# Matmuls on ones in TensorE's waits, the routing gather dealt out, and key projections moved around the compression

### What does this kernel compute?

```python
def hier_moe(x, wg, bg, we, be, w1, w3, w2):
    ...
    pg = jax.nn.softmax((xt @ wg + bg).astype(jnp.float32), axis=-1)
    g_top = jnp.argmax(pg, axis=-1)
    ...
    top_v, top_i = lax.top_k(pe, MOE_TOPK)
    ...
    for e in range(MOE_EXPERTS):
        hid = jax.nn.silu(xt @ w1[e]) * (xt @ w3[e])
        y = y + gate[:, e:e + 1] * (hid @ w2[e])
    return y.reshape(b, s, dm)

def nsa_mixer(x, w_in, w_phi_k, w_phi_v, cmp_pos, w_o):
    ...
    q, kc, vc, ks, vs, kw, vw, gl = jnp.split(x @ w_in, cuts, axis=-1)
    ...
    def compress(a, w_phi):
        blocks = a[:, cmp_idx] + cmp_pos[:, None, :]
        blocks = jnp.swapaxes(blocks, 2, 3).reshape(b, n_cmp, g, NSA_CMP_LEN * d)
        return blocks @ w_phi

    k_cmp, v_cmp = compress(kc, w_phi_k), compress(vc, w_phi_v)
    ...

def reference(x, ...):
    for i in range(DEPTH):
        y = mla_mixer(...) if i == 0 else nsa_mixer(...)
        x = layer_norm(DN_ALPHA * x + y, ln1_g[i], ln1_b[i])
        y = hier_moe(x, moe_wg[i], moe_bg[i], moe_we[i], moe_be[i], moe_w1[i], moe_w3[i], moe_w2[i])
        x = layer_norm(DN_ALPHA * x + y, ln2_g[i], ln2_b[i])
    return x
```

### What was edited?

Five things are done. (1) `keep_clock` runs 128x128 matmuls on a tile of ones, whose results nothing reads: 9 before the first product, 8 between the second tile's logits and its list positions in each layer, and 13 in the norm between the layers. GpSimd sets the ones first of all for that. (2) The gather of the first tile is split: two quarters at once, then one behind the second tile's transposes and one behind its router product; it uses banks 6 and 7 in turn, and the alpha x products go to other places in the order. (3) VectorE and ScalarE load three (ScalarE two) of the register values that address the list places before the second tile's routing ends, not after it. (4) The selected keys are projected before the compression and the local keys right behind it; VectorE pads the local keys before the compressed softmax. (5) Each compression step is two matmuls of 64 columns of weights on 64 moving columns, in place of one with 128 on 128.

```diff
@@ -81,6 +81,9 @@
 OWN = 6
 SLOT = 4096
 NB = 512
+WARM_UP = 9
+ROUTE_FILL = 8
+NORM_FILL = 13
 
 
 C_ID = 0
@@ -160,7 +163,7 @@
         for n, b in (("logitsT", 0), ("logits", 1), ("list", 0), ("place", 1)):
             plan.add(f"{n}{l}0", b)
         for q in range(4):
-            plan.add(f"gather{l}0{q}", 4 + q)
+            plan.add(f"gather{l}0{q}", 6 + q % 2)
         for n, b in (("logitsT", 0), ("logits", 3), ("list", 2), ("place", 1)):
             plan.add(f"{n}{l}1", b)
         for q, b in enumerate((0, 3, 2, 1)):
@@ -195,8 +198,8 @@
         plan.add(n, b)
     for q in range(4):
         plan.add(f"nq{q}", 4 + q)
-    for n, b in (("kc", 2), ("vc", 3), ("cmp", 4), ("ks", 5), ("vrep", 6), ("cs", 7),
-                 ("kw", 4), ("vs", 6), ("pcT", 7)):
+    for n, b in (("kc", 2), ("vc", 3), ("ks", 5), ("cmp", 4), ("kw", 2), ("vrep", 6), ("cs", 7),
+                 ("vs", 6), ("pcT", 7)):
         plan.add(n, b)
     for h in range(H):
         plan.add(f"near{h}", h % 2)
@@ -389,7 +392,7 @@
         n_pt = [n_pt_all[:, i * 6 * P:(i + 1) * 6 * P] for i in range(PROB_BUFS)]
         streams_f = n_pt_all[:, 0:2 * G * S]
         n_bias = [n.take(3 * P) for _ in range(2)]
-        cmp_f = n.take(2 * G * CMP_PAD)
+        cmp_f = n.take(G * CMP_PAD)
         n_const = n.take(C_END - C_CB)
         cmp_bias = n_const[:, 0:C_VIS - C_CB].rearrange("p (t h n) -> p t h n", t=NT, h=H)
         any_visible = n_const[:, C_VIS - C_CB:C_DIST - C_CB]
@@ -451,7 +454,7 @@
         rms_loaded, router_loaded = sem("rms_loaded"), sem("router_loaded")
         ln_loaded = [sem("first_norm_loaded"), sem("second_norm_loaded")]
         nsa_loaded = sem("nsa_tables_loaded")
-        consts_set = sem("consts_set")
+        consts_set, ones_set = sem("consts_set"), sem("ones_set")
         dve_step = sem("dve_step")
         var_ready, rstd_ready = sem("variance_ready"), sem("rstd_ready")
         x_ready = sem("x_ready")
@@ -697,10 +700,10 @@
 
         @block.gpsimd
         def _(pool):
+            pool.memset(ones[:, :], 1.0).then_inc(ones_set, 1)
             pool.dma_start(rms_gain, a["rms_gain"]).then_inc(rms_loaded, 16)
             pool.memset(le8[:, :, EPG:], -HUGE).then_inc(consts_set, 1)
             pool.memset(neg_half, -0.5).then_inc(consts_set, 1)
-            pool.memset(ones[:, :], 1.0).then_inc(consts_set, 1)
             pool.wait_ge(w_in_loaded[0], 16)
             pool.dma_start(const[:, :], a["const"][:, 0:C_KEPT]).then_inc(const_loaded, 16)
             pool.dma_start(m_const, a["const"][:, C_MASK:C_MLA_END]).then_inc(const_loaded, 16)
@@ -709,7 +712,7 @@
                 pool.dma_start(router_w[:, :], a["router_w"][l]).then_inc(router_loaded, 16)
                 pool.dma_start(router_b, a["router_b"][l:l + 1, :].to_broadcast([P, NR])).then_inc(router_loaded, 16)
 
-            pool.wait_ge(consts_set, 3)
+            pool.wait_ge(consts_set, 2)
 
             def inverse_root(k, out, in_):
 
@@ -759,6 +762,10 @@
 
         @block.tensor
         def _(pe):
+            def keep_clock(count, b):
+                for _ in range(count):
+                    pe.matmul(bank[b][:, 0:P], ones[:, :], ones[:, :], start=True, stop=True)
+
             def tile_transposes(name, k, t):
 
                 normed(pe, k, t)
@@ -834,10 +841,10 @@
                     pe.matmul(bk(nm)[:, 0:NE], ones[:, :], member[:, 0, :], start=False, stop=True)
                 fill(pe.matmul(bk(nm)[:, NE:3 * NE], ones[:, :], member_before[:, t, :], start=True, stop=True), nm)
 
-            def gather(l, t):
+            def gather(l, t, quarters=range(4)):
 
                 pe.wait_ge(pick_ready, NT * l + t + 1)
-                for q in range(4):
+                for q in quarters:
                     nm = f"gather{l}{t}{q}"
                     may_fill(pe, nm)
                     for k in (2 * q, 2 * q + 1):
@@ -856,21 +863,24 @@
                 project(kind, 1, 1, (2,))
                 tile_logits(l, 0)
                 project(kind, 1, 1, (3, 4, 5))
-                pe.wait_ge(consts_set, 3)
+                pe.wait_ge(ones_set, 1)
                 list_positions(l, 0)
                 project(kind, 1, 1, (6, 7))
 
             def experts(l, xname):
                 expert_positions(l, 0)
-                gather(l, 0)
+                gather(l, 0, (0, 1))
+                alpha_x(l, 0)
                 tile_transposes(xname, 2 * l, 1)
-                alpha_x(l, 0, (0,))
+                gather(l, 0, (2,))
                 routed_tile_logitsT(l, xname, 1)
-                alpha_x(l, 0, (1,))
+                gather(l, 0, (3,))
                 tile_logits(l, 1)
-                alpha_x(l, 1)
+                alpha_x(l, 1, (0,))
+                keep_clock(ROUTE_FILL, 0)
                 list_positions(l, 1)
                 expert_positions(l, 1)
+                alpha_x(l, 1, (1,))
                 gather(l, 1)
 
                 def two_experts(out, src, names, chunks, cols_all, cols, parts=()):
@@ -981,6 +991,8 @@
                 pe.nop()
 
 
+            pe.wait_ge(ones_set, 1)
+            keep_clock(WARM_UP, 7)
             for k in range(KD):
                 for i, (k0, _) in enumerate(PIECES):
                     if k == k0:
@@ -1077,6 +1089,7 @@
             rest_of_tokens(0)
 
 
+            keep_clock(NORM_FILL, 0)
             tile_transposes("x2T", 1, 0)
 
             def columns_T(out, w, c0):
@@ -1112,6 +1125,9 @@
                 for half in range(2):
                     bank_of_columns(f"nq{2 * c + half}" if c < 2 else ("kc", "vc")[half], w, 2 * half * P)
 
+            loaded(pe, "nsa_s")
+            w_s = view("nsa_s", NSA_COLS, KD)
+            bank_of_columns("ks", w_s, 0)
             pe.wait_ge(phi_loaded, 16)
             phi = view("nsa_phi_kw", P, CMP_STRIDE)
             drained(pe, "kc")
@@ -1119,12 +1135,12 @@
             pe.wait_ge(pos_placed, 1)
             may_fill(pe, "cmp")
             for r in range(CMP_STRIDE):
-                ins = pe.matmul(bk("cmp")[:, 0:2 * G * CMP_PAD], phi[:, r, :], streams_f[:, r::CMP_STRIDE],
-                                start=(r == 0), stop=(r == CMP_STRIDE - 1))
+                for w in range(2):
+                    ins = pe.matmul(bk("cmp")[HD * w:HD * (w + 1), 0:G * CMP_PAD], phi[:, r, HD * w:HD * (w + 1)],
+                                    streams[:, w, :, r::CMP_STRIDE], start=(r == 0), stop=(r == CMP_STRIDE - 1))
             fill(ins, "cmp")
-            loaded(pe, "nsa_s")
-            w_s = view("nsa_s", NSA_COLS, KD)
-            bank_of_columns("ks", w_s, 0)
+            loaded(pe, "nsa_phi_kw")
+            bank_of_columns("kw", view("nsa_phi_kw", KVC, KD, off=SLOT // 2), 0)
 
             pe.wait_ge(cmp_kv_ready, 1)
             may_fill(pe, "vrep")
@@ -1142,8 +1158,6 @@
                     ins = pe.matmul(bk("cs")[:, c0:c0 + 2 * CMP_PAD], nqT[:, i, t * P:(t + 1) * P], kbd[:, i // 2, :],
                                     start=True, stop=True)
             fill(ins, "cs")
-            loaded(pe, "nsa_phi_kw")
-            bank_of_columns("kw", view("nsa_phi_kw", KVC, KD, off=SLOT // 2), 0)
             def nsa_scores(h):
 
                 i, x = divmod(h, 2)
@@ -1244,18 +1258,25 @@
                 for s in range(2):
                     xT_copy(xname, s)
                 router_copy(l, 0)
-                for q in range(4):
+                def gathered(q):
+
                     nm = f"gather{l}0{q}"
                     filled(act, nm)
                     drain(copy(xs[:, 2 * q:2 * q + 2, 0:S], bk(nm)[:, :].rearrange("p (k s) -> p k s", k=2)), nm)
+
+                gathered(0)
+                gathered(1)
                 xT_copy(xname, 2)
+                gathered(2)
                 router_copy(l, 1)
+                gathered(3)
 
                 for q in range(4):
                     drained(act, f"gather{l}0{q}")
                 copy(xe[:, 0, :, 0:CAP], xs[:, :, 0:CAP]).then_inc(first_tile_in[0], 1)
+                drained(act, f"place{l}0")
+                kept = [act.value_load(starts[0:1, 2 * NE + x:2 * NE + x + 1], min_val=0, max_val=CAP) for x in range(2)]
                 drained(act, f"place{l}1")
-                kept = [act.value_load(starts[0:1, 2 * NE + x:2 * NE + x + 1], min_val=0, max_val=CAP) for x in range(2)]
                 at = act.value_load(starts[0:1, NE + 1:NE + 2], min_val=0, max_val=P)
                 for x in range(2):
                     act.wait_ge(first_tile_in[x], l + 1)
@@ -1558,9 +1579,13 @@
                 layer_norm(2 * l, 1)
                 places(l, 0)
                 xT_copy(xname, 3)
+                drained(dve, f"place{l}0")
+                kept = [dve.value_load(starts[0:1, 2 * NE + x:2 * NE + x + 1], min_val=0, max_val=CAP) for x in range(2)]
+                at0 = dve.value_load(starts[0:1, 1:2], min_val=0, max_val=P)
                 route(l, 1)
                 picks(l, 1)
                 places(l, 1)
+                return kept, at0
 
```

(22 more changed lines are left out.)

### Where does the old version spend its time?

One profiled execution on the slowest core, in us unless ns is written; L12 is line 12 of the kernel. 1 busy time (PEld: TensorE's weight loads), 2 busy tenths in 40 slices (PEclk: granted clock), 3 DMA queues, 4 the chain that ended last, 5 costly groups with the idle time before them and its releaser, 6 DMA issues.

```text
span 768.5 us, 8698 instructions
## 1 busy us (share of the span) xinstructions
PE 717.7 (93%) x3206; PEld 356.6 (46%) x3206; DVE 231.5 (30%) x787; ACT 150.9 (20%) x409; POOL 40.0 (5%) x53
## 2 busy tenths in 40 slices
PE   7998998999999987997998999999899999997995
PEld 4447645433333332334887966646433333332331
DVE  0247536321101110104001479735521111110104
ACT  0228602211101110100101158602211001110100
POOL 1200000000000000002200034100000000000000
PEclk9999999999999999998999999999999999999998
DMA  8993056699999999999954050054699999999992
GB/s 326 411 382 111 1 220 240 246 394 432 428 427 427 431 426 428 426 357 390 388 175 170 10 209 2 1 219 151 265 406 432 426 430 428 425 432 426 428 372 86
DMA packets 30907, 237.84 MB, mean 309 GB/s; under 512 B 2416, under 2 KB 4768, under 8 KB 18192
## 3 DMA queue, kind: packets, MB, share of 16 engines
q1 hardware_dynamic: 29568, 232.86, 74.6%
q0 software_dynamic: 1296, 4.40, 1.5%
HBM read 236.20 MB, written 1.05 MB: 309 GB/s over the span
## 4 chain that ended last, share of the span: by engine, by line
PE 74%; DMA 12%; DVE 10%; issue 2%; ACT 1%; DVEq 0%; SPq 0%; ACTq 0%
PE bank L888 36%; DMA weight_slots<-in_moe_w 11%; PE bank L1085 7%; PE bank L791 7%; PE bank L907 6%; PE bank L1028 4%; PE bank L996 3%; DVE work L1419 2%; DVE work L1837 2%; PE bank L1103 1%; PE bank L938 1%; PE bank L1122 1%; PE bank L1158 1%; DVE x_tok L1451 1%; PE bank L1071 1%
## 5 line engine op out<-in xcount | busy, mean ns | idle before, releaser
L888 PE MATMUL bank<-weight_slots,work 128*64 128x512 f32 x1056 | 295.4, 597 | 10.8 <-DMA weight_slots<-in_moe_w 9.4
L888 PE MATMUL bank<-work 128*64 128x512 f32 x480 | 169.1, 594 | 4.0 <-DMA weight_slots<-in_moe_w 2.9
L888 PEld LDWEIGHTS bank<-weight_slots,work 128*64 128x64 f32 x1056 | 95.2, 138 | 158.0 <-issue 155.7
L1226 ACT ACTIVATE work<-bank 128x512 f32<-128x512 f32 (+6 forms) x120 | 53.6, 476 | 270.3 <-PE bank L943 154.3
L888 PEld LDWEIGHTS bank<-work 128*64 128x64 f32 x480 | 52.0, 137 | 77.3 <-issue 75.7
L1643 DVE TENSOR_TENSOR work<-work,bank 128x512 f32<-128x512 f32 x16 | 11.0, 688 | 223.0 <-PE bank L888 223.0
L907 PE MATMUL bank<-work 128*128 128x512 f32 x128 | 61.2, 605 | 0.0
L791 PE MATMUL bank<-weight_slots,work 128*128 128x512 f32 x128 | 59.0, 601 | 0.0
L1085 PE MATMUL bank<-xT,weight_slots 128*128 128x256 f32 x256 | 55.8, 379 | 0.0
L1085 PEld LDWEIGHTS bank<-xT,weight_slots 128*128 128x128 f32 x256 | 48.6, 190 | 6.6
L1291 ACT ACTIVATE work<-bank 128x512 f32<-128x512 f32 x16 | 9.6, 597 | 140.5 <-PE bank L888 140.5
(11 more groups left out here) (185 smaller groups left out, 606.5 us busy)
## 6 DMA issues: line engine op xcount, KB each, us to landing
weight_slots<-in_moe_w SPq DMA_DIRECT2D x58, 2048.0 KB, 21.5
work<-in_moe_w SPq DMA_DIRECT2D x30, 2048.0 KB, 22.1
weight_slots<-in_moe_w SPq DMA_DIRECT2D x16, 1024.0 KB, 11.3
weight_slots<-in_nsa_w_in SPq DMA_DIRECT2D x4, 2048.0 KB, 19.5
weight_slots<-in_mla_w_o SPq DMA_DIRECT2D x2, 2048.0 KB, 31.1
weight_slots<-in_nsa_w_o SPq DMA_DIRECT2D x2, 2048.0 KB, 11.7
weight_slots<-in_mla_w_kvb SPq DMA_DIRECT2D x1, 2048.0 KB, 19.6
work<-in_ln POOLq DMA_DIRECT2D x4, 512.0 KB, 11.3
```

The costliest lines, as they stand in the source:

```text
L888: ins = pe.matmul(out[CAP * x:CAP * (x + 1), :], src(x, k), ws[x][:, k, cols], start=(k == 0), stop=(k == chunks - 1))
L1226: return act.activation(out, in_, ACT.Copy)
```

### What were the times without the change?

| | |
|---|---|
| time, median of 3 | 773.59 us (771.82 to 777.36) |
| the profiled execution's own time | 770.74 us |
| its span | 768.5 us |
| TensorE matmul busy | 717.7 us, 93% of the span |
| VectorE busy | 231.5 us, 30% |
| ScalarE busy | 150.9 us, 20% |
| GpSimd busy | 40.0 us, 5% |
| mean granted TensorE clock | 0.988 |
| moved by DMA | 237.84 MB, mean 309 GB/s |
| chain that ended last | PE 74%, DMA 12%, DVE 10%, issue 2%, ACT 1% |

### What happened to the run time?

New time over old: 0.9849, so faster.

| | before | after |
|---|---|---|
| time, median | 772.88 us (771.82 to 777.36, 4 runs) | 761.62 us (760.64 to 762.73, 4 runs) |
| ratio | | 0.9849, 95% interval 0.9818 to 0.9881 |
| the profiled execution's own time | 770.74 us | 760.85 us |
| its span | 768.5 us | 758.8 us |
| mean granted TensorE clock | 0.988 | 0.994 |

The changed kernel is 1.5% faster: 11.3 us between the medians, 9.7 us between the spans of the two profiled executions. The granted clock is TensorE's clock as a share of its full speed: 1.00 is 2.4 GHz and 0.50 is 1.2 GHz.

What follows compares the result with a forecast made beforehand. Where the change acts, TensorE or a short VectorE-to-TensorE chain was taken to bound, not the weight stream. Gains 2.7 + 2.5 + 1.5 + 1.1 + 0.3 + 1.0 less 0.6 made 8.5 us: 765.0 us predicted, range 760.5 to 769.5.

Steps and rivals of the forecast that it cites:

- The norm between the layers: Wait at 353 to 356 us, then clock 0.50: filling it returns 2.4 us at the first value product, 2.7 us in all.
- The transposes ahead of it: Transposes at the norm between the layers: about 0.5 us of the 2.7 us come back with the wait filled.
- The wait ahead of the compression: TensorE's 2.54 us wait for the shifted streams, filled by 7 us of selected-key work: gain 2.5 us.
- The compression: 7.21 us for 32 instructions; in two halves possibly side by side, between half of that and all: gain 1.5 us.
- The first routing: Layer 0's gather, 5.34 us partly at clock 0.54, takes 4.2 at full clock: gain 1.1 us, less 0.3 for dealt quarters.
- the dealt gather delays the second tile's logits: Gather quarters between the second tile's transposes and its logits cost about 0.3 us in each layer.
- The second routing: Layer 1: gather not cold, so only earlier register loads help, 0.3 us, against about 0.3 us lost to gather quarters.
- The start: First 64 instructions take 20 us, about 1.5 us over later pace; warm-up fits into the 5.18 us wait: gain 1 us.
- An earlier first pair ends the mixture as much earlier: Weight stream stalls until the first pair's products free slots, so pairs started earlier should end as much earlier.
- The strongest way to slower: Fills run past waits, compression halves don't overlap and lengthen by weight loads, routing delays add: near 775 us.

### Why was the prediction right, and where a term was off?

The prediction was 765.0 us, in a range of 760.5 to 769.5, from a sum of 8.5 us; the kernel took 761.62 us, in the range and faster by over 1% as held likelier (0.56). One term was mis-sized and one part of the mechanism was missed.

**The main cause.** The change fills or removes waits of TensorE and keeps its clock up; with the matmuls on ones taken out of the changed kernel it took 767.99 us, 6.4 us of the 11.3 us gained. The compression in one piece again took 764.58 us (3.0 us of it), and the old order of the key projections 763.44 us (1.8 us). The three add up to 11.2 us, and so nearly in part by luck: between the profiled executions the same three are 7.0, 3.3 and 2.8 us, 13.1 together, where the whole change is worth 9.7. Each was taken out of the changed kernel alone, and part of what the ones bring there only pays back what the new order of the routing costs, as shown below. So these three carry the gain, but their shares are not sure to a microsecond.

**The norm between the layers, said to give 2.7 us: right, 2.81.** The value product behind the wait took 6.70 us at a granted clock of 0.50; with 13 matmuls on ones in the wait the clock stays at 1.00 and it takes 4.33 us; without the ones, all else changed, it takes 6.91 us at 0.50 again. The transposes ahead of it, said to give 0.5 us, gave 0.45: from the first of them to the product it took 2.08 us in place of 2.53, and 2.34 without the ones. The filling ends at 354.77 us and the transposes start at 354.88, when VectorE has their input ready, so it delays nothing. A granted clock of 0.50 is 1.2 GHz, one of 1.00 is 2.4 GHz.

**The wait ahead of the compression, said to give 2.5 us: right.** The projection of the selected keys now fills it. With the old order put back the wait returned at exactly 2.54 us; the median moved by 1.8 us and the profiled span by 2.8.

**The compression, said to give 1.5 us: mis-sized, 3.47.** The estimate stood between no gain and half the time, as if it were open whether the two halves of 64 weight columns overlap. They do: 64 instructions take 3.74 us where 32 of double width took 7.21. Both forms feed TensorE the same number of moving columns, 64 times 64 and 32 times 128, so that one after another, at the same pace, the halves would take as long as before. The kernel before showed this too: the first products of a pair of experts fill TensorE's weights with 64 columns for each expert, in two halves, and took 13.91 us for 64 instructions of 512 moving columns, 0.217 us each, while the alpha x products, with 128 weight columns and 512 moving ones, took 0.43 us each. The Trainium skill, TensorEngine Tiling (Array Packing), section When to Use Tiling, names weights of 64 columns as the case for twofold column tiling; by that the trace agrees. What both forms pay besides is the spacing of their moving columns, 16 float32 or 64 bytes apart: laid side by side (other values, the same amount of work), the 32 instructions took 3.73 us and not 7.15, and the halves 2.09 and not 3.81. The change left this cost in place. The Trainium skill, SBUF — State Buffer, section Door 1: The DMA port swizzle, says that accesses which each cross into a new line of 16 bytes pay a penalty; the runs agree in direction, with nearly a factor of two between the two spacings tried; no run varied the spacing further, so none shows where the cost begins. The pace was readable ahead: 7.21 us / 32 = 0.225 us for 128 columns, while projections with 256 columns take 41.44 us / 192 = 0.216 us.

**The first routing, said to give 1.1 less 0.3 us: right, 0.75.** The gather at full clock takes 4.20 us in place of 5.34. Against this the dealt gather delays the second tile's logits, by 0.4 us where 0.3 were said: with the gather whole again the way from the transposes to the list positions fell from 7.20 to 6.80 us in both layers, and 6.80 is what it took before the change. The whole kernel then took 760.86 us, not to be told from 761.62.

**The second routing, said to come out even: right in size, with a part missed.** It lost 0.10 us up to the first pair. The rows split this as forecast: the dealt gather costs 0.40 us, and the 0.31 us are gone for which TensorE stood idle ahead of the first pair while VectorE loaded register values. No run put these loads alone back, so their part is read from the chain of waits and not shown by an experiment. But the prediction took the fill to be idle there, since the gather before was not cold. In the new order it is needed: without it the gap ahead of the list positions is 2.06 us in this layer, where the old order had 1.21, the clock falls to 0.50 and the gather takes 5.67 us. So the new order of the routing steps made a loss of its own, and its fill pays that back; part of the 6.4 us of the fills is such repayment. Against the kernel before, the routing of layer 1 without fills would be slower by about 1.55 us (98.90 against 97.35 us, from the copy of the selected values to the first pair).

**The start, said to give 1.0 us: right, 0.93.** TensorE now waits 0.32 us for a piece of the weights inside the first product. Without the ones the stretch up to the first query product took 1.45 us longer. That the clock was the cause at the start is argued only: the rows give 1.00 there with and without the warm-up, and only the pace differs (11 instructions between 5 and 8 us in the changed kernel, 5 without the ones). The pace of the ones themselves speaks for it: the 18 instructions of the warm-up took 4.21 us, 0.23 us each, and the 26 in the norm between the layers 3.06 us, 0.12 us each, both at a recorded 1.00. So the recorded figure doesn't account for the pace in the first microseconds.

**An earlier first pair ends the mixture as much earlier: right.** In layer 0 the stretch from the first pair to the norm took 211.70 us before and 211.72 after, though the DMA share is 1.00 in nearly all of it. The transfers stand still until the first products free slots (the DMA share was 0.00 from 139 to 141 us in the kernel before), so their whole train moves with TensorE. In layer 1 the stretch grew by 0.47 us; the waits for weights lie elsewhere in it, and no run took this apart.

**The strongest way to slower** needed fills that run past the waits, halves that don't overlap, and delays in the routing; only the delays came, 0.4 us in each layer.

### What carries over to other kernels?

Look behind each wait of TensorE for the granted clock and for an operation that is slower than its twin elsewhere: here 2.4 us of a 6.70 us product were that. When work is moved out of a gap, check the gap that it leaves, since the new order of the routing without fills ran a gather at a clock of 0.50 where it had run at 1.00. Divide each stage's time by its instructions and columns, and where the pace is half that of a like matmul look at the spacing of the moving operand and at whether weights of half width can run side by side.

### What did the runs show of the hardware?

- A matmul with moving float32 columns 16 elements apart ran at about half the pace of one with adjacent columns: 0.223 against 0.117 us for 128 columns (7.15 and 3.73 us over 32 instructions).
- Two halves of 64 weight columns ran at once: 64 instructions of 64 moving columns took 2.09 us with adjacent columns, where 32 of 128 moving columns, as many in all, with weights of 128 columns took 3.73.
- The granted clock fell to 0.50 once with no idle time of TensorE at all, in the one profile of the kernel with the compression in one piece on adjacent columns. It fell during 32 instructions of 32 columns, behind the compression and a projection, and the next product took 6.47 us in place of 3.70. The same instructions had no such effect before the change, after it, or with the halves on adjacent columns. What decides it stays open.
- A slower clock need not cost anything. In the run with the old order of the projections the compression ran mostly at a granted clock of 0.50 and took 3.91 us; at 1.00 it took 3.74. With its columns spaced by 16 elements it is most likely the reading of them that sets its pace; only the doubling by the spacing was measured.
- A gap of 2.54 us, behind the same run of projections, was followed by a clock of 0.50 in that run and by 1.00 in the profile before. Gaps of 2.07 and 2.06 us with short matmuls around them, in the run without matmuls on ones, were followed by 0.50 in both layers. In the kernel before, the same code with the same gaps of 1.21 and 0.92 us was followed by 0.54 in layer 0, where the gather took 5.34 us, and by 1.00 in layer 1, where it took 4.20. So a gap of such a length may or may not cost the clock, and one profile doesn't settle it.
